# Another order of ScalarE's and VectorE's work in the last head of differential attention

**Profiler page.** How to read it: one execution, slowest core, us unless ns; L and a number is a source line. 1 busy time by engine, 2 the same in 40 slices (tenths; PEclk the granted TensorE clock), 3 DMA queues, 4 the chain that set the end, 5 groups by cost and what they waited for, 6 DMA issues and landing times.

```text
span 1966.5 us, 27288 instructions
## 1 busy us (share of the span) xinstructions
PE 1941.5 (99%) x10578; PEld 1675.8 (85%) x10578; DVE 1248.4 (63%) x2219; ACT 826.1 (42%) x1377; POOL 318.6 (16%) x257
## 2 busy tenths in 40 slices
PE   9999999999999999999999999999999999999997
PEld 8898888888898988888888889887878888888897
DVE  7676666267774754388877425786673878774256
ACT  5233333244565522344444334455553444442343
POOL 1332332101341100101111010120112011110102
PEclk9999999999999999999999999999999999999999
DMA  4323222222212235332232332241122322333221
GB/s 172 103 78 100 87 81 92 91 86 98 65 44 75 82 97 137 105 97 86 86 108 97 119 96 75 86 133 64 44 63 69 95 86 89 104 103 121 96 68 64
DMA packets 54839, 179.02 MB, mean 91 GB/s; under 512 B 6167, under 2 KB 10775, under 8 KB 54712
## 3 DMA queue, kind: packets, MB, share of 16 engines
q1 hardware_dynamic: 54712, 177.29, 28.7%
HBM read 172.55 MB, written 4.72 MB: 90 GB/s over the span
## 4 chain that ended last, share of the span: by engine, by line
PE 93%; DVE 4%; ACT 1%; issue 1%; POOL 0%; DMA 0%; DVEq 0%; SPq 0%; ACTq 0%; POOLq 0%
PE pb L829 89%; PE pb L2737 1%; PE pb L932 1%; DVE WL L810 1%; PE pb L916 1%; DVE FR L1048 0%; PE pb L1767 0%; PE pb L2782 0%; PE pb L920 0%; DVE X L1013 0%; ACT WH L799 0%; PE pb L1414 0%; DVE FR L903 0%; DVE FD L1004 0%; DVE T L3007 0%
## 5 line engine op out<-in xcount | busy, mean ns | idle before, releaser
L829 PE MATMUL pb<-FR,WH 128*128 128x512 f32 (+1 forms) x5100 | 1444.6, 369 | 7.7 <-DVE FR L1048 3.2
L829 PEld LDWEIGHTS pb<-FR,WH 128*128 128x128 f32 x5100 | 915.4, 189 | 165.2 <-issue 5.6
L829 PE MATMUL pb<-FR,WL 128*128 128x512 f32 (+1 forms) x2550 | 935.3, 367 | 0.0
L810 DVE TENSOR_TENSOR WL<-stage,WH 128x1024 fp32r<-128x1024 f32 (+1 forms) x311 | 402.4, 1311 | 402.8 <-ACT WH L799 401.7
L829 PEld LDWEIGHTS pb<-FR,WL 128*128 128x128 f32 x2550 | 481.0, 189 | 79.6
L799 ACT ACTIVATE WH<-stage 128x1024 fp32r<-128x1024 f32 (+1 forms) x311 | 319.6, 1050 | 116.1 <-PE pb L829 102.0
L829 PE MATMUL pb<-WH,FR 128*128 128x256 f32 x832 | 155.9, 285 | 0.4 <-DVE WL L810 0.4
L829 PEld LDWEIGHTS pb<-WH,FR 128*128 128x128 f32 x832 | 131.6, 192 | 1.2 <-DVE WL L810 0.8
L1291 POOL TENSOR_TENSOR acc<-acc,T 128x512 f32<-128x512 f32 (+1 forms) x52 | 62.8, 1209 | 410.1 <-ACT T L1262 275.1
L829 PEld LDWEIGHTS pb<-FR 128*128 128x128 f32 x752 | 109.2, 190 | 10.9 <-issue 2.7
L829 PE MATMUL pb<-WL,FR 128*128 128x256 f32 x416 | 117.6, 283 | 0.0
(11 more groups left out here) (237 smaller groups left out, 1651.4 us busy)
## 6 DMA issues: line engine op xcount, KB each, us to landing
stage<-in_ws SPq DMA_DIRECT2D x310, 512.0 KB, 3.7
scr<-FD SPq DMA_DIRECT2D x16, 160.0 KB
X<-in_xT SPq DMA_DIRECT2D x8, 256.0 KB, 7.0
FD<-in_decay SPq DMA_DIRECT2D x8, 256.0 KB, 4.0
FD<-scr SPq DMA_DIRECT2D x1, 2048.0 KB, 8.6
out_dram<-X SPq DMA_DIRECT2D x16, 128.0 KB, 1.7
FD<-in_rope_b SPq DMA_DIRECT2D x2, 512.0 KB, 3.4
FD<-in_pT SPq DMA_DIRECT2D x4, 256.0 KB, 5.1
```

What stands on the lines that cost most here:

```text
L810: dve.tensor_tensor(lo, src, hi.bitcast(F32), ALU.subtract).then_inc(*self.tick("w_lo", ("w_lo", u)))
L829: m = pe.matmul(out, l, r, start=first and i == 0, stop=last and i == n - 1)
```

**Old kernel.**

| what | value |
|---|---|
| time, median of 3 | 1968.92 us (1968.81 to 1969.57) |
| profiled execution | 1968.39 us, its span 1966.5 us |
| TensorE matmuls busy | 1941.5 us, 99% |
| VectorE busy | 1248.4 us, 63% |
| ScalarE busy | 826.1 us, 42% |
| GpSimd busy | 318.6 us, 16% |
| mean granted clock of TensorE | 0.997 of full |

**Reference program.**

```python
def diff_attention(h, k, v, dist_bias, w_q, lam_vecs, subln_g, w_o, lambda_init):
    ...
        logits = jnp.einsum('bqhmd,bkhmd->bhmqk', qb.astype(jnp.float32), kf) * scale
        logits = logits + bias[None, :, None]
        logits = jnp.where((dist >= 0)[None, None, None], logits, -jnp.inf)
        probs = jax.nn.softmax(logits, axis=-1)
        attn = probs[:, :, 0] - lam * probs[:, :, 1]
        return jnp.einsum('bhqk,bkhe->bqhe', attn, vf)
    ...
    o = rms_norm(o, subln_g) * (1.0 - lambda_init)
    return o.reshape(b, s, V_WIDTH).astype(h.dtype) @ w_o
```

**Change tried.** Only the lists of ScalarE and VectorE change, and there only head 7. ScalarE's `finish(5)` moves before the exponentials of block 1, `rounded(5)` behind them, and `values(6)` before the exponentials of block 3. VectorE's `finish(5)` moves before `scores(7, 2)`. `sums_of(6)` is split: its first instruction (`mean_of`), which waits for TensorE's sums, moves before `combine(7, 2)`; the root (`root_of`) stays where it was. TensorE's and GpSimd's lists stay.

```diff
 (ScalarE, act_dif)
             scores(h, 0)
             if h:
                 turn(h - 1, 3)
-            scores(h, 1)
-            if h >= 2:
-                finish(h - 2)
-            if h == 7:
+            if h < 7:
+                scores(h, 1)
+                if h >= 2:
+                    finish(h - 2)
+                scores(h, 2)
+                key(h + 1)
+                scores(h, 3)
+                if h:
+                    values(h - 1)
+            else:
+                finish(5)
+                scores(7, 1)
+                rounded(5)
                 out(DIF_OUT["head 7, c"])
-            scores(h, 2)
-            if h < 7:
-                key(h + 1)
-            else:
-                rounded(5)
+                scores(7, 2)
                 out(DIF_OUT["turn"])
-            scores(h, 3)
-            if h:
-                values(h - 1)
+                values(6)
+                scores(7, 3)
             turn(h, 0)
             turn(h, 1)
...
 (VectorE, dve_dif)
-        def sums_of(h):
-            v, y, e = [self.small((x, h), 4) for x in ("hv", "hy", "he")]
+        def mean_of(h):
+            v, e = [self.small((x, h), 4) for x in ("hv", "he")]
             dve.wait_ge(*self.at("he", h))
             dve.wait_ge(*self.at("pe", "dif", "hs", h))
             dve.scalar_tensor_tensor(out=v, in0=self.place["dif", "hs", h][:, 0:4], scalar=1.0 / 128, in1=e,
                                      op0=ALU.mult, op1=ALU.add).then_inc(
                 *self.tick("o_var", ("hv", h), ("free", "dif", "hs", h)))
+
+        def root_of(h):
+            v, y = [self.small((x, h), 4) for x in ("hv", "hy")]
             dve.wait_ge(*self.at("hv", h))
             self.dve_rsqrt(dve, ("dif", "o", h), v, y, ("hy", h))
+
+        def sums_of(h):
+            mean_of(h)
+            root_of(h)
...
             else:
+                finish(h - 2)
                 scores(h, 2)
-                finish(h - 2)
                 combine(h, 0)
                 out(DIF_OUT["head 7, c"])
                 scores(h, 3)
                 out(DIF_OUT["turn"])
             c = (h + 1) // 2
-            if h % 2 and h < 7:
+            if h == 7:
+                mean_of(6)
+            elif h % 2:
                 self.lo_to(dve, BLOCK["w_kv_2", 3, 9 + 2 * c])
             combine(h, 2)
             floor_of(h)
...
-        sums_of(6)
+        root_of(6)
         turn(7, 2)
         turn(7, 3)
         finish(6)
```

**Outcome.** New time over old: 0.9979, so close to no change.

| | before | after |
|---|---|---|
| time, median of 15 runs each | 1968.81 us (1967.19 to 1970.26) | 1964.48 us (1963.90 to 1966.16) |
| ratio, 95% interval | | 0.9979 (0.9972 to 0.9986) |
| profiled execution, its span | 1968.39 us, 1966.5 us | 1965.02 us, 1962.9 us |
| TensorE busy | 1941.5 us | 1940.2 us |

The kernel became faster by 0.21%, that is about 4.1 us by the ratio, 2.8 to 5.5 us by its interval. The timeline of TensorE in head 7 after the change answers to the earlier trace rows. Both bracketed waits are gone. The rows are, in order: the values of head 6, step (5, 0), two turns, the square sums, and steps (0, 1) and (0, 2).

What follows compares the result with a forecast made beforehand. The prediction took the kernel to be bound by TensorE, 99% busy. Waits of 2.4 us plus low clock of 1.7 us gave 4.1 us at most, less 0.3 for thin margins: about 3.8 us, so 1965.1 us, range 1964.2 to 1967.8.

Steps and rivals of the forecast that it cites:

- That only TensorE's loss in this head can be won, and that the rest keeps it: Last head: TensorE, 99% busy, bounds the kernel; only its losses there can be won, and everything behind should keep the gain.
- That the two waits cost 2.4 us: TensorE in the last head: waits of 1.19 us before step (5, 0) and 0.84 us before head 6's sums lose 2.4 us.
- That the wait for GpSimd and the wait for the square go: GpSimd ends at 1471.0, ahead of TensorE's 1472.2; head 6's square ends near 1473.3, just when TensorE comes to the sums.
- That the values of head 6 start as before: TensorE, head 6's values: they end about 1472.6, when the square starts; no gain at their start was listed.
- That the early mean is the same work elsewhere, and at worst a danger: VectorE, head 6's mean: same work moved, waiting only while the last exponentials run; root ready about 1478.6, no new wait.
- That the low clock costs 1.7 us and follows from the idle pieces: TensorE behind the two idle pieces: clock at 0.59 and 0.56 slows square sums and two output steps, another 1.7 us.
- That thin margins take 0.3 us: Head 6's square and root: margins of a few tenths, for which 0.3 us was taken off the 4.1 us gain.
- The way to 1966.5 us: The clock still sinks because the short score, sum and spread matmuls stay; only 2.4 us come.
- The way to slower: VectorE waits for late head 6 sums before the last combine; turns (7, 2) and (7, 3) are late, TensorE idles: 1970.5 us.
- The time: Whole kernel: 1965.1 us; chances 0.38 for faster by over 0.2%, 0.54 for within 0.2%, 0.08 for slower.

**Why the prediction was right, and where its reasons were not.**

The main cause of the result: TensorE goes through its list in order, and in the last head three things stood in series on it, of which the later ones only became longer waits when an earlier one went. It waited 1.19 us for GpSimd's low part of head 5, then 0.84 us for ScalarE's square of head 6. Behind them stood the PSUM bank of head 6's square sums, which the next but one output product needs and which VectorE's mean frees; before the change this was no wait yet. The change takes the two waits and nearly all of the third away, and with them the low clock. TensorE starts the last group of output products 3.82 us earlier, counted from the square sums of head 5 (39.53 instead of 43.35 us; this count is called the distance). The time fell from 1968.81 to 1964.48 us, ratio 0.9979 (0.9972 to 0.9986).

Shown by runs that held only parts of the change: with head 5's rounding early and nothing else, the wait of the square sums grew from 0.84 to 2.50 us and the distance was 43.61 us, no gain. With the square alone early, a wait of 1.21 us for the mean appeared, and the distance was 42.15 us. With the mean alone early it was 43.36 us. With rounding and square early but the mean late, TensorE idled 2.88 us at that bank, and the distance was 43.68 us, the time 1969.66 us against 1968.96: nothing was left of the gain. With the sums moved to another bank in that last kernel the gain was all there, 39.50 us, and 1965.10 us against 1969.51. The early mean together with only one of the other two parts was not run.

- **That only TensorE's loss in this head can be won, and that the rest keeps it.** Right. The gain is 3.85 us at the spread of head 6's root and 3.82 us some 21 us later.
- **That the two waits cost 2.4 us.** Right. The sums of head 6 start 2.54 us earlier, of which 0.19 us have another source, named below.
- **That the wait for GpSimd and the wait for the square go.** Right, and in time nearly as worked out: GpSimd's subtraction ended at 1470.4 and step (5, 0) started at 1471.94; the square ended at 1472.7 and the sums started at 1473.01, without a wait.
- **That the values of head 6 start as before.** Missed by 0.19 us. VectorE's multiplication of head 5 ended at 1470.18 before, just ahead of their start at 1470.34, and it is what frees their bank. With it early they start 0.19 us sooner, in the change and in the kernel with the early rounding alone (9.00 instead of 9.19 us behind head 5's sums). Where it stays late, they start at 9.17 to 9.19 us.
- **That the early mean is the same work elsewhere, and at worst a danger.** This is the step that failed. The prediction took the mean for a step on the way to the root, ready "as TensorE wants it", and saw in it only a way to lose time. It is the condition of the whole gain: without it, and with the sums left in their bank, the kernel took as long as before. Its semaphore has a second event, the freeing of the bank, in the line of code that the diff moves; the profile of before did not show the wait, since the bank was free at 1477.65 us (mean at 1477.50, 0.15 us long) and TensorE, slowed by the low clock, loaded the weights of step (0, 2) at 1477.94. The expectation for the kernel with all of the change but the early mean repeated the error: it allowed 0.3 us, and 4.15 us were measured (43.68 less 39.53). The Trainium skill, PSUM — Partial Sum Buffer, section "PSUM bank collisions raise a hardware error", has the rule that a semaphore must guard PSUM by bank and partition quadrant and not by address. The kernel does so: sums of four columns hold a tile of 512 columns back. That an unguarded access would be an error, no run here shows.
- **That the low clock costs 1.7 us and follows from the idle pieces.** The cause is borne out: in a kernel with the orders of before but the idle pieces filled with spare products, the granted clock stayed at 1.00 where it had been 0.59 and 0.56, 1.2 GHz for most of that time. This agrees with the Trainium skill, TensorE: Matmul & The Clock Gate, "Part 1: The HAM clock gate", by which the clock follows how busy TensorE has lately been. The size was too large: that kernel's distance was 1.2 us shorter, and between head 6's sums and the spread of its root the change itself gained 1.31 us (3.85 less 2.54). At full clock the second step behind the sums has to wait for the bank, which the low clock had hidden.
- **That thin margins take 0.3 us.** The size was right by luck. The square had 0.3 us to spare and cost nothing; what was lost is about 0.35 us at the freed bank (1.03 us between two steps where 0.68 to 0.70 is usual), as the mean stands behind a 1.22 us weight subtraction. It is the same 0.35 us by which the gain from the clock fell short.
- **The way to 1966.5 us**, that the clock still sinks because the short products stay. It did not come: they stayed, and the granted clock was 1.00 in every stretch of 2 us from 1466 to 1482.
- **The way to slower**, that VectorE waits for the sums ahead of the last combine. It did not come: the mean started as soon as the subtraction ended, and VectorE idled 0.38 us for the exponential in any case. It needs late sums, as in the kernel with the early mean alone, where VectorE idled 2.12 us; even there nothing was lost (distance 43.36 us).
- **The time.** Predicted 1965.1 us, measured 1964.48. That no new wait ate the gain was the doing of the early mean, for a reason that the prediction did not have, so the close number is in part luck. The larger chance had been put on a difference within 0.2%; the ratio lies just beyond it, and its interval reaches to both sides.

**What to carry to other kernels.**

Before an instruction is called neutral, read every event that its semaphore carries: an early reader of a PSUM bank can be worth more than the value it computes, and moving the small tile to a bank that the next products do not need can give the same (39.50 us with the mean late, 39.53 us with it early). On an engine that is busy all the time but for a few waits, follow its list past the visible waits to the next resource it will need, since removing one wait uncovers the next, and a low clock can hide one. For effects near 0.1%, measure from one instruction to another inside the trace, and compare kernels that have each part alone with one that has all but one.

**What the runs showed of the hardware.**

In one execution each, the granted clock sank behind TensorE's idle pieces of 1.19 and 0.84 us, 1.3 us apart (1473.62 to 1474.90), in the kernel before, and behind pieces of 1.18 and 0.84 us with the early mean alone (0.73 and 0.50 in the two stretches of 2 us from 1476). It sank behind one piece of 2.50 us (0.74 and 0.50), and in the course of one of 2.88 us (0.82 and 0.50). It did not sink with two of 1.18 and 1.21 us that lay 2.9 us apart (the first ended at 1475.02, the second began at 1477.90), with the idle pieces filled, or after the change. What decides between these is left open, and chance in one execution is not ruled out. The low clock of the kernel before lasted about 3.4 us, an estimate from 0.59 and 0.56 in two stretches of 2 us, and cost 1.2 us net, since a wait that it had hidden came out without it.
